# Expert pass of a hybrid decoder in one round of 28 tiles, with weight rows of 14336 bytes, and the first gains loaded alone

### Which function is being tuned?

```
def swiglu(h, w_gate, w_up, w_down):
    return (jax.nn.silu(h @ w_gate) * (h @ w_up)) @ w_down

top_vals, top_idx = lax.top_k(tokens @ router_w, 2)
top_w = softmax(top_vals); combine = sum(one_hot(top_idx, 8) * top_w)
for e in range(8):                       # w_gate[e], w_up[e]: 1024 x 3584, w_down[e]: 3584 x 1024
    out += combine[:, e:e+1] * swiglu(tokens, w_gate[e], w_up[e], w_down[e])
return rmsnorm(x + out, final_norm_g)
```

### Which lines change?

Gate and up are computed for all 28 hidden tiles in one round, over two groups of four input blocks, in five PSUM banks that are zeroed first by TensorE and, between gate and up, by VectorE. Four slots hold one block each, 128 rows of 14336 bytes. The gathered tokens of the current group are copied into four blocks of `xcur` as slots come free. All four down rounds come after up, and VectorE multiplies in eight pieces. In layer 0 the 8 rows of `norm_mix_g` are loaded right after the first half of x, and turned and copied alone; the other vectors follow after the first projection.

```diff
@@ -39,10 +39,12 @@
 FT = FFE // P
 FB = 7
 NR = FT // FB
-NH = 2
-HT = FT // NH
-HSLOT = HT * P
-PARTS = (range(0, 4), range(4, 7), range(7, 11), range(11, 14))
+HS = 4
+HG = 2 * (D // P) // HS
+HSLOT = FT * P
+PARTS = (range(0, 6), range(6, 12), range(12, 18), range(18, 23), range(23, 28))
+NB = len(PARTS)
+PIECES = ((0, 0, 6), (1, 6, 7), (1, 7, 12), (2, 12, 14), (2, 14, 18), (3, 18, 21), (3, 21, 23), (4, 23, 28))
 DSLOTS = 6
 SW = 256
...
@@ -659,14 +667,19 @@
 
                 n0, n1 = L[l]["qkv"][:2]
                 column = lambda n: (lambda s, k: weights(n)[:, k, s * P:(s + 1) * P])
+                if l == 0:
+                    first_gains()
                 transposes_of_hn(l, 0, 0)
-                vectors(l)
+                if l:
+                    vectors(l)
                 arrived(n0)
                 ps0 = proj_bank(l, raw_ready, 1)
                 hnT_ready.wait(pe, l, 2)
                 half_tokens(ps0, column(n0), 0)
+                if l == 0:
+                    vectors(l)
                 transposes_of_hn(l, 0, 1)
-                pe.wait_ge(vec_ready, l + 1)
+                pe.wait_ge(vec_ready, l + 2)
                 arrived(n1)
                 ps1 = proj_bank(l, raw_ready, 2)
...
@@ -1245,55 +1258,55 @@
                 gather(0)
                 pe.wait_ge(passes_ready, 1)
                 n_pass = pe.value_load(pass_expert[0:1, 0:1], min_val=MIN_PASSES, max_val=MAX_PASSES)
-                hidden_banks = (B[2], B[3], proj[0], proj[1])
                 with pe.Fori(0, n_pass) as i:
                     pe.wait_ge(sc_added, i * 4 + 4)
                     for half in range(2):
                         mm(B[4 + half][:, 0:4 * CAP], zeros[:, 0:P], zeros[:, :], start=True, stop=False,
                            skip_group_check=True)
-                    with pe.Fori(0, NH) as h:
-
-                        def hidden(side):
-
-                            for n in range(KD):
-                                if n % 4 == 0:
-                                    pe.wait_ge(xg_ready, i * 2 + (n // 4 + 1))
-                                pe.wait_ge(hid_loaded[n], i * (32 * NH) + h * 32 + side * 16 + 16 * (slot_count[n] + 1))
-                                for q in range(4):
-                                    if n == 0:
-                                        pe.wait_ge(hid_free, i * (8 * NH) + h * 8 + side * 4 + (ff_base + q + 1))
-                                    for f in PARTS[q]:
-                                        at = f - PARTS[q][0]
-                                        ins = columns_mm(hidden_banks[q], slice(at * CAP, (at + 1) * CAP),
-                                                         hidden_slot(n)[:, f * P:(f + 1) * P], xgT[:, n, :],
-                                                         start=(n == 0 and at == 0), stop=(n == KD - 1))
-                                    if n == KD - 1:
-                                        ins.then_inc(hid_mm, 1)
-                                if n < KD - 1:
-                                    ins.then_inc(hid_used, 1)
-
-                        def down(r):
-
-                            for f in range(FB):
-                                if f == PARTS[0][0] or f == PARTS[1][0]:
-                                    pe.wait_ge(hid_free, i * (8 * NH) + h * 8 + r * 2
-                                               + (ff_base + 8 + (1 if f == PARTS[0][0] else 2)))
-                                n, at = min(f, DSLOTS - 1), max(f - (DSLOTS - 1), 0)
-                                if at == 0:
-                                    pe.wait_ge(dwn_loaded[n], i * (16 * NR) + h * 32 + r * 16 + 16 * (slot_count[KD + n] + 1))
-                                for k in range(KD):
-                                    ins = columns_mm(B[4 + k // 4], slice(k % 4 * CAP, (k % 4 + 1) * CAP),
-                                                     down_slot(n)[:, at, k * P:(k + 1) * P], heT[:, f, :],
+                    pe.wait_ge(xg_ready, i * (4 * HG) + 4)
+                    for bank in hidden_banks:
+                        columns_mm(bank, slice(0, CAP), zeros[:, 0:P], zeros[:, 0:CAP], start=True, stop=False)
+
+                    def hidden(side, g):
+
+                        for n in range(HS):
+                            pe.wait_ge(xg_ready, i * (4 * HG) + side * 8 + g * 4 + (n + 1))
+                            pe.wait_ge(hid_loaded[n], i * (16 * HG) + side * 32 + g * 16 + 16 * (slot_count[n] + 1))
+                            for q in range(NB):
+                                if n == 0:
+                                    pe.wait_ge(hid_free, i * FREED + side * (q + 1) + ff_base)
+                                for f in PARTS[q]:
+                                    at = f - PARTS[q][0]
+                                    ins = columns_mm(hidden_banks[q], slice(at * CAP, (at + 1) * CAP),
+                                                     hidden_slot(n)[:, f * P:(f + 1) * P], xcur[:, n, :],
                                                      start=False, stop=False)
-                                    if f == FB - 1 and k % 4 == 3:
-                                        ins.then_inc(dwn_mm, 1)
-                                if n < DSLOTS - 1:
-                                    ins.then_inc(dwn_used, 1)
-
-                        with pe.Fori(0, 2) as side:
-                            hidden(side)
-                        with pe.Fori(0, 2) as r:
-                            down(r)
+                                if n == HS - 1:
+                                    ins.then_inc(hid_mm, 1)
+                            if n < HS - 1:
+                                ins.then_inc(hid_used, 1)
+
+                    def down(r):
+
+                        for f in range(FB):
+                            if f == 0 or f == 2:
+                                pe.wait_ge(hid_free, i * FREED + r * 2 + (ff_base + NB + (1 if f == 0 else 2)))
+                            n, at = min(f, DSLOTS - 1), max(f - (DSLOTS - 1), 0)
+                            if at == 0:
+                                pe.wait_ge(dwn_loaded[n], i * (16 * NR) + r * 16 + 16 * (slot_count[KD + n] + 1))
+                            for k in range(KD):
+                                ins = columns_mm(B[4 + k // 4], slice(k % 4 * CAP, (k % 4 + 1) * CAP),
+                                                 down_slot(n)[:, at, k * P:(k + 1) * P], heT[:, f, :],
+                                                 start=False, stop=False)
+                                if f == FB - 1 and k % 4 == 3:
+                                    ins.then_inc(dwn_mm, 1)
+                            if n < DSLOTS - 1:
+                                ins.then_inc(dwn_used, 1)
+
+                    with pe.Fori(0, 2) as side:
+                        with pe.Fori(0, 2) as g:
+                            hidden(side, g)
+                    with pe.Fori(0, NR) as r:
+                        down(r)
                     selection_rows(i)
                     for half in range(2):
...
+                    pe.wait_ge(vec_ready, 1)
                 pe.transpose(proj[1][:, 0:V_ROWS], vec_rows[0:V_ROWS, l, :], ident[0:V_ROWS, 0:V_ROWS]).then_inc(vec_mm, 1)
+
+            def first_gains():
+
+                pe.wait_ge(fgain_loaded, 16)
+                pe.transpose(proj[1][:, V_NMG:V_NMG + KD], vec_rows[V_NMG:V_NMG + KD, 0, :],
+                             ident[V_NMG:V_NMG + KD, V_NMG:V_NMG + KD]).then_inc(vec_mm, 1)
 
             pe.wait_ge(ident_ready, 1)
...
@@ -1593,12 +1614,11 @@
             act.wait_ge(passes_ready, 1)
             n_pass = act.value_load(pass_expert[0:1, 0:1], min_val=MIN_PASSES, max_val=MAX_PASSES)
             with act.Fori(0, n_pass) as i:
-                for h in range(NH):
-                    for q in range(4):
-                        lo, n = PARTS[q][0], len(PARTS[q])
-                        act.wait_ge(hid_mm, i * (8 * NH) + (hid_base + 8 * h + q + 1))
-                        A(sge[:, lo:lo + n, :], (B[2], B[3], proj[0], proj[1])[q][:, 0:n * CAP].rearrange("p (f n) -> p f n", f=n),
-                          ACT.Silu).then_inc(hid_free, 1)
+                for q in range(NB):
+                    lo, n = PARTS[q][0], len(PARTS[q])
+                    act.wait_ge(hid_mm, i * (NB * HG) + (hid_base + NB + q + 1))
+                    A(sge[:, lo:lo + n, :], hidden_banks[q][:, 0:n * CAP].rearrange("p (f n) -> p f n", f=n),
+                      ACT.Silu).then_inc(gate_read, 1)
                 for half in range(2):
                     act.wait_ge(dwn_mm, i * (2 * NR) + (down_base + 2 * NR - 1 + half))
                     A(yT[:, 4 * half:4 * half + 4, :], B[4 + half][:, 0:4 * CAP].rearrange("p (k n) -> p k n", k=4),
@@ -2030,10 +2050,26 @@
                 v.wait_ge(seld, i * 3 + 3)
 
             def gathered(i):
-                for q in range(2):
-                    v.wait_ge(gather_mm, i * 2 + (q + 1))
```

(170 more changed lines are left out.)

### What does the profiler show before the change?

The page is one execution under the profiler, slowest core; times in us unless marked ns, Lnnn a source line. Parts: engine busy times, 40 slices in busy tenths (PEclk is TensorE's granted clock), DMA queues, the critical chain, the costliest instruction groups (busy, mean ns, idle before and its releaser), DMA issues.

```text
span 1981.3 us, 68659 instructions
## 1 busy us (share of the span) xinstructions
PE 1915.3 (97%) x31758; PEld 1686.6 (85%) x31758; DVE 391.4 (20%) x942; ACT 285.4 (14%) x612; POOL 89.8 (5%) x174
## 2 busy tenths in 40 slices
PE   7999999999999999999999899999999999999998
PEld 7888788887778688878888799989999899999997
DVE  3445331110000234633211201010010101010101
ACT  1323332010000122332310100000000000000001
POOL 4011100000000001011100000000000000000000
PEclk9999999999999999999999899999999999999999
DMA  8422223476433051412346699999999999999996
GB/s 248 128 65 88 64 86 113 139 262 202 160 122 107 23 170 46 127 45 65 107 147 217 224 354 414 407 411 417 407 416 406 418 411 416 411 416 415 414 414 247
DMA packets 183535, 483.03 MB, mean 244 GB/s; under 512 B 13118, under 2 KB 111628, under 8 KB 183436
## 3 DMA queue, kind: packets, MB, share of 16 engines
q1 hardware_dynamic: 183436, 481.55, 64.6%
HBM read 480.46 MB, written 1.05 MB: 243 GB/s over the span
## 4 chain that ended last, share of the span: by engine, by line
PE 88%; DMA 6%; DVE 3%; ACT 1%; issue 1%; SPq 0%; POOL 0%; DVEq 0%; ACTq 0%
PE bank L647 37%; PE bank L634 19%; PE bank L1181 7%; DMA pool<-in_moe_w_down_dram 6%; PE bank L1104 4%; PE bank L1141 4%; PE bank L746 3%; PE bank L1120 3%; PE bank L695 2%; PE bank L1307 1%; PE bank L739 1%; PE bank L1067 1%; DVE pool L1832 1%; PE bank L1027 0%; PE bank L1004 0%
## 5 line engine op out<-in xcount | busy, mean ns | idle before, releaser
L647 PE MATMUL bank<-pool 128*64 128x80 f32 x21504 | 765.6, 233 | 26.8 <-DMA pool<-in_moe_w_down_dram 18.7
L647 PEld LDWEIGHTS bank<-pool 128*64 128x64 f32 x21504 | 751.4, 137 | 42.4 <-DMA pool<-in_moe_w_down_dram 21.5
L634 PE MATMUL bank<-hnT,pool 128*128 128x256 f32 x1856 | 427.1, 383 | 0.5 <-DVE pool L1894 0.4
L634 PEld LDWEIGHTS bank<-hnT,pool 128*128 128x128 f32 x1856 | 345.4, 190 | 55.3 <-issue 9.3
L2061 DVE TENSOR_TENSOR pool<-pool,bank 128x320 f32<-128x320 f32 x64 | 27.4, 446 | 670.8 <-PE bank L647 670.8
L1181 PEld LDWEIGHTS bank<-hnT,pool 128*128 128x128 f32 x640 | 121.6, 190 | 23.4 <-issue 7.6
L1181 PE MATMUL bank<-hnT,pool 128*128 128x256 f32 x640 | 140.7, 379 | 0.0
L1600 ACT ACTIVATE pool<-bank 128x320 f32<-128x320 f32 x64 | 25.2, 404 | 540.8 <-PE bank L647 540.8
L574 POOL TENSOR_TENSOR pool<-pool,level_mask 128x256 f32<-128x256 f32 x72 | 53.5, 758 | 742.3 <-DVE pool L1751 489.4
L1104 PE MATMUL bank<-oT,pool 128*128 128x256 f32 x384 | 85.4, 380 | 0.0
L1104 PEld LDWEIGHTS bank<-oT,pool 128*128 128x128 f32 x384 | 72.8, 190 | 10.2 <-issue 0.3
(11 more groups left out here) (321 smaller groups left out, 1205.0 us busy)
## 6 DMA issues: line engine op xcount, KB each, us to landing
pool<-in_moe_w_gate_dram SPq DMA_DIRECT2D x128, 896.0 KB, 13.1
pool<-in_moe_w_up_dram SPq DMA_DIRECT2D x128, 896.0 KB, 8.4
pool<-in_moe_w_down_dram SPq DMA_DIRECT2D x160, 512.0 KB, 7.1
pool<-in_w_in_dram SPq DMA_DIRECT2D x66, 1024.0 KB, 5.4
pool<-in_moe_w_down_dram SPq DMA_DIRECT2D x32, 1024.0 KB, 9.3
pool<-in_ffn_w_gate_dram SPq DMA_DIRECT2D x11, 1024.0 KB, 7.5
pool<-in_ffn_w_up_dram SPq DMA_DIRECT2D x11, 1024.0 KB, 5.5
pool<-in_ffn_w_down_dram SPq DMA_DIRECT2D x11, 1024.0 KB, 5.0
```

What stands on the lines that cost most here:

```text
L634: ins = mm(ps[:, s * T:(s + 1) * T], w[:, k, (j + s) * P:(j + s + 1) * P], hnT[:, k, :], start=(k == 0), stop=(k == KD - 1))
L647: ins = mm(bank[rows, cs], w[:, rows], rhs, start=start, stop=stop, skip_group_check=True)
```

### How fast was the old version?

| what | value |
|---|---|
| measured time, median of 3 | 1981.91 us (1981.67 to 1983.06) |
| profiled execution, its own time / span | 1983.47 us / 1981.3 us |
| TensorE matmul busy | 1915.3 us (97%) |
| VectorE / ScalarE busy | 391.4 us / 285.4 us |
| DMA over the span | 483.03 MB, 244 GB/s |
| gate and up loads | 128 each, 896 KB |
| down loads | 160 of 512 KB, 32 of 1024 KB |
| chain of waits, by engine | PE 88%, DMA 6%, DVE 3% |
| matmuls of the expert pass | 21504 records, 765.6 us |
| start of the scatter, two passes in a row | 1436.54 us / 1543.00 us |
| turn between two passes, last down matmul to next gate matmul | 1220.4 us to 1228.4 us |

### Did it help?

Run time went up by 0.8%.

The changed kernel takes 1997.74 us (median of 4 runs, 1996.34 to 2000.2); the kernel before, timed again beside it, 1982.49 us. The ratio is 1.008 (95% interval 1.0061 to 1.0098): slower by 0.8%, some 15 us, where 1974 us had been forecast. The profiled execution took 1998.56 us with a span of 1996.4 us, 15.1 us above the span before.

The account below looks back on a forecast made before the run. The prediction took weight transfers to bound the kernel where the change acts, with TensorE close behind. It summed 1981.9 - 7 (long rows) + 1.5 (first pass) - 2.5 (start) = 1973.9, rounded to 1974 us, range 1963 to 1983.

Parts of the forecast that it names:

- the DMA queue ends each pass some 7 us behind TensorE: Expert passes: the queue should therefore not run dry after the first pass, where 1.5 us was charged.
- a load of 4.4 us against 3.9 us of matmuls: Four gate and up slots of 1.84 MB: a 4.4 us load can start only when 3.9 us of matmuls freed the slot.
- the new zeroing, copies and pieces on VectorE: VectorE work added in the expert pass: claimed to fall off the path, with no time charged.
- gate and up at 425 GB/s: Gate and up loads: rows of 14336 bytes estimated at 425 GB/s, 69.1 us instead of 70.1 per pass.
- their worth at 7 us: Longer gate and up rows: 1.0 us saved per pass, 7 us over seven steady passes.
- The early gains: Kernel start: multiply into hnT starts near 9.3 us instead of 11.92, and TensorE should keep 2.5 us.
- The other side: Expert passes: coarse slots empty the DMA queue some 2 us each, no rate gain, 1995 us; chance of slower 0.10.

### Why was the prediction wrong?

**The main cause.** The time rose because the change puts all four down rounds in a row through one set of slots, the last of which holds two tiles. Each change of round exposes the way from "slot free" through the request and the transfer to "tiles there", three times a pass instead of twice, and the first time with a late start. With that one slot split into two, and nothing else changed, the kernel took 1974.0 us instead of 1997.7 (some 23 us less by the ratios to the kernel before on each chip), and the idle time of TensorE ahead of the pass's matmuls fell from 40.9 to 8.0 us. The same split in the kernel before the change gave only 6 us, so some 17 to 18 us of what the slot costs came with the new order, more than the 15 us lost. The rates fit this: before the change a pass took 106.7 us, and its bytes alone need 105.9 us (29.4 MB at 419 and 14.7 MB at 410 GB/s, an estimate from measured rates), so most waits hid behind busy DMA engines. After it they need 104.4 us by the rates of the long rows, and the pass took 108.9: the waits now also leave the DMA engines idle. With the slot split the pass took 105.8 us.

**The step that failed.** The prediction said that the DMA queue ends each pass some 7 us behind TensorE and so should not run dry after the first pass; it took a kernel bound by transfers to stay so. The trace of the changed kernel shows a DMA share of 0.73 to 0.84 at the start of the down phase and 403 GB/s over five passes, where it was 413 before. The prediction weighed the gate and up slots, a load of 4.4 us against 3.9 us of matmuls, and put the way of the two-tile down slot at nothing, though the order of the down rounds around it changed. In the chain of waits of the changed kernel the request for that slot and its use are 6.3 to 7.6 us apart, and TensorE has work for only 5.6 us in between. In one such piece of 6.45 us the load's own bytes account for 2.6 us at 410 GB/s and the single tiles ahead of it in the queue for 2.2 us; some 1.7 us are neither. The Trainium skill, page "DMA: Bandwidth & Descriptors", section "Anatomy of one DMA — SWDGE (gpsimd) path", puts a fixed cost of about 2 us beside the bytes on a transfer that GpSimd issues, most of it the confirmation of the write. These loads are issued by SyncE, and the last row ends only 0.4 us before the use, so no run here shows how much of the 1.7 us is of that kind.

**Where the rest of the loss lies.** The prediction had the new zeroing, copies and pieces on VectorE fall off the path. The trace lists no wait of TensorE for a copy or a piece, but the banks are not free: it waits 0.5 us in each pass for a bank that VectorE clears between gate and up, and spends 0.37 us clearing five banks itself, 6.9 us in all. No run took the zeroing away alone. Two kernels with single down slots and rows of 7168 bytes, one in the old layout and one in the new, took 1975.7 and 1983.3 us on one chip, so the layout as a whole costs 7.6 us, or a little more, since the second also has the earlier start. Beside this, in two of the passes TensorE's granted clock fell for a while from 2.4 to 1.2 GHz after it had stood still for about 2 us, which added at most some 4 us, as an estimate.

**What was right.** The loads with longer rows are faster. The prediction put gate and up at 425 GB/s; the median row of 14336 bytes took 536 ns on its engine and one of 7168 took 274, which over 16 engines is 428 and 419 GB/s. It put their worth at 7 us. With seven single down slots and the long rows the kernel took 1974.0 us, with the same slots, rows of 7168 bytes and twice as many of these loads 1983.3 us, on two chips; by their ratios to the kernel before, 8 us. The kernel as changed does not show the gain in its time, since its DMA engines were not always busy. The early gains were put at 2.5 us; in the trace the first expert gather is 1.9 us earlier, as the first projection then waits for its weights, and the kernel before with this part alone was 1 us faster (ratio 0.9982, 0.9966 to 0.9999), so the size is not settled. That the changed kernel with seven single down slots lands on the forecast 1974 us is partly chance: the split brought a gain, and the bank zeroing a cost, that were not in the forecast.

**The other side, as stated.** The prediction named coarse slots that leave the queue empty for 2 us a pass, 1995 us, as the strongest way to a slower kernel, under a chance of 0.10. The size was close, partly by luck, as that case had no gain in rate, and the rate of the long rows did rise. The mechanism was a part: loading and releasing the four gate and up slots in halves gave 1990.1 us, some 7 us less than the changed kernel although its rows were short again; what the finer slots alone give, up to some 15 us, no run shows. Asking for one more gate block ahead of the down rounds, which fills the empty stretch, made it some 12 us slower (2007.9 us). So it was the arrival of the down tiles, and not the empty queue, that had to be priced.

### What carries over to other kernels?

This kernel, at a DMA share of 1.02, was bound by transfers only as long as its order of loads kept the queue fed (0.99 and 10 GB/s less after the change). When the order changes, lay the release of each slot, the request, the arrival and the use on one time line, and compare that path with the work TensorE has in the meantime. The last slot of a ring needs this most, since its request waits for the whole round. Halving its load was worth some 23 us in the new order and 6 us in the old one. And filling an empty queue with loads that are not urgent can delay the urgent ones behind them: here it cost some 12 us.

### What did the runs show of the hardware?

- Idle time that the waits name is not what its removal brings. Splitting the down slot took 18.7 us of waits out of the kernel before and made it 6 us faster, since the same matmuls then took 774.3 us instead of 765.6 in step with the transfers; in stretches of 4 us in which TensorE stood "busy" all the time, the profile shows this only as 104 to 106 records in place of 122, here and in the changed kernel with its slot split.
- One core drew 410 GB/s with rows of 4096 bytes, 419 with 7168 and 427 to 435 with 14336, each at a DMA share of about 1.0: with the longer rows the ceiling moves by 4% or more. The loads differ in size as well, and no run separates the two.
- In two passes of the changed kernel the granted clock fell after TensorE had stood idle, for 2.15 us in the pass shown and for 2.05 us in the other. The longest gap of all, 2.22 us, brought no fall, and the kernel before, whose gaps of this kind last at most 1.7 us, has none between its first and last scatter:

```profile
1525.00:1528.00 3.00, 2.51 (x54) 2.51 (x56) 0.00 (x0) 0.00 (x0) 0.00 (x0) 0.78 1.03 422
1528.00:1531.00 3.00, 3.00 (x64) 3.00 (x62) 0.41 (x1) 0.00 (x0) 0.00 (x0) 0.66 0.86 281
```

  A mean clock of 0.78 and 0.66 means that part of each stretch ran at 1.2 GHz instead of 2.4. The 64 records after the gap took 3.51 us, where the same work took 2.46 us after the next gap. That pass took 110.8 us, where the mean is 108.9. Exposed waits can cost a little more than their own length.
- The wait from a request to the use of its load is in part the queue ahead of it. In a piece of 6.45 us for a load of 1 MB, 1.9 MB of 4096-byte rows moved, 0.9 MB of them for loads asked for earlier, and the last row ended 0.4 us before the use.
